# Four blocks of x and K weights, loaded through two DMA queues instead of one

## The edit

The second and the fourth block are issued by ScalarE on its own queue, ahead of the coefficients. SyncE issues the first and the third block, then the V tile and the rest as before. The semaphores and the waits stay as they were.

```diff
         def _(sp):
 
             sp.dma_start(head[:, 0:KT + HEAD], first_d).then_inc(head_in[0], 16)
-            for i in range(1, PAIRS):
-                sp.dma_start(head[:, KT + i * HEAD:KT + (i + 1) * HEAD], head_d[i - 1]).then_inc(head_in[i], 16)
+            sp.dma_start(head[:, KT + 2 * HEAD:KT + 3 * HEAD], head_d[1]).then_inc(head_in[2], 16)
             sp.dma_start(ring[0][:, KT * P:CHUNK], v_tile_d).then_inc(slot_in[0], 16)
...
         @block.scalar
         def _(act):
+            for i in (1, 3):
+                act.dma_start(head[:, KT + i * HEAD:KT + (i + 1) * HEAD], head_d[i - 1]).then_inc(head_in[i], 16)
             act.dma_start(coef[:, :], coef_d).then_inc(coef_in, 16)
```

## What the kernel has to compute

```python
h = rms_norm(x, attn_norm_w)
q, k, v, bg, cg, u = split(h @ w_in)          # 512, 128, 128, 512, 512, 512 columns
q, k = rms_norm(q, q_norm_w), rms_norm(k, k_norm_w)   # per head of 64
attn = sliding_window_attention(q, k, v, sinks)       # window 128
conv = bg * causal_dwconv3(cg * u, conv_mix_w)
mix = concat(rms_norm(attn), rms_norm(conv))          # each with its own gain
x = x + mix @ w_out
h = rms_norm(x, ffn_norm_w)
g, uu = split(causal_dwconv3(h @ w_up, ffn_conv_w))   # 2816 columns each
return x + (silu(g) * uu) @ w_down
```

## The kernel as it stood

| what | value |
|---|---|
| time, median of 3 runs | 184.76 us (184.45 to 185.24) |
| profiled execution | 185.22 us, span 183.4 us on the slowest core |
| TensorE matmul busy | 176.4 us (96%) |
| VectorE busy | 123.0 us (67%) |
| ScalarE busy | 62.6 us (34%) |
| DMA, mean over the span | 275 GB/s, 50.38 MB |
| chain that ended last | TensorE 92%, DMA 4% |

### One profiled run, no edit

One profiled execution on the slowest core, in us unless ns is written; L12 is line 12 of the kernel. 1 busy time (PEld: TensorE's weight loads), 2 busy tenths in 40 slices (PEclk: granted clock), 3 DMA queues, 4 the chain that ended last, 5 costly groups with the idle time before them and its releaser, 6 DMA issues.

```text
span 183.4 us, 3523 instructions; the slowest of 8 cores (181.4 to 183.4 us)
## 1 busy us (share of the span) xinstructions
PE 176.4 (96%) x1361; PEld 165.4 (90%) x1361; DVE 123.0 (67%) x361; ACT 62.6 (34%) x142; POOL 9.5 (5%) x30
## 2 busy tenths in 40 slices
PE   7679999999999999999999999999999999999992
PEld 7458999798899999999999999999999999999981
DVE  0452235898052320899999999888888888888853
ACT  3313333375412234633333333332222333332130
POOL 1000000000020273000000000000000000000000
PEclk9978999999999999999999999999999999999998
DMA  6999999999999399999999999999999999300003
GB/s 174 246 293 349 339 336 345 336 348 343 339 341 334 98 279 275 311 347 341 327 359 343 339 336 352 338 332 325 309 316 327 331 316 314 129 0 0 4 0 114
DMA packets 7935, 50.38 MB, mean 275 GB/s; under 512 B 880, under 2 KB 1264, under 8 KB 2160
## 3 DMA queue, kind: packets, MB, share of 16 engines
q1 hardware_dynamic: 7632, 49.82, 82.3%
q10 hardware_dynamic: 288, 0.35, 0.6%
HBM read 49.64 MB, written 0.52 MB: 274 GB/s over the span
## 4 chain that ended last, share of the span: by engine, by line
PE 92%; DMA 4%; SPq 1%; DVE 0%; issue 0%; DVEq 0%
PE bank L518 70%; PE bank L705 17%; DMA head<-x_and_k 4%; PE bank L554 1%; PE bank L611 1%; PE bank L543 1%; PE bank L718 0%; SPq L306 0%; PE bank L618 0%; PE bank L593 0%; PE bank L567 0%; DVE prob L940 0%; PE bank L655 0%; SPq L304 0%; DVE xg L748 0%
## 5 line engine op out<-in xcount | busy, mean ns | idle before, releaser
L518 PEld LDWEIGHTS bank<-xg,ring 128*128 128x128 f32 x976 | 115.3, 191 | 3.5 <-issue 0.8
L518 PE MATMUL bank<-xg,ring 128*128 128x130 f32 (+2 forms) x976 | 117.6, 278 | 0.0
L921 DVE TENSOR_TENSOR wd_lo<-ring,wd_hi 128x1024 fp32r<-128x1024 f32 x22 | 26.8, 1219 | 3.6 <-ACT wd_hi L484 3.5
L484 ACT ACTIVATE wd_hi<-ring 128x1024 fp32r<-128x1024 f32 x22 | 22.8, 1042 | 0.0
L497 ACT ACTIVATE act_hi<-gated 128x128 fp32r<-128x128 f32 x22 | 6.8, 311 | 36.7 <-DVE gated L930 36.7
L705 PE MATMUL bank<-wd_hi,act_hi 128*128 128x512 f32 x44 | 19.1, 434 | 0.0
L495 ACT ACTIVATE silu_g<-acc_g 128x128 f32<-128x128 f32 x22 | 6.8, 310 | 32.0 <-DVE acc_g L914 32.0
L705 PE MATMUL bank<-wd_hi,act_lo 128*128 128x512 f32 x44 | 17.3, 393 | 0.0
L705 PE MATMUL bank<-wd_lo,act_hi 128*128 128x512 f32 x44 | 17.1, 388 | 0.0
L914 DVE SCALAR_TENSOR_TENSOR acc_u<-z,coef_sb,acc_u 128x128 f32<-128x128 f32 x44 | 15.5, 352 | 1.6
L914 DVE SCALAR_TENSOR_TENSOR acc_g<-z,coef_sb,acc_g 128x128 f32<-128x128 f32 x44 | 15.5, 352 | 1.6
(11 more groups left out here) (127 smaller groups left out, 116.1 us busy)
## 6 DMA issues: line engine op xcount, KB each, us to landing
ring<-weights SPq DMA_DIRECT2D x45, 1024.0 KB, 10.3
head<-x_and_k SPq DMA_DIRECT2D x3, 385.0 KB, 6.6
ring<-v_tile SPq DMA_DIRECT2D x1, 512.0 KB, 9.2
head<-x_and_k_first SPq DMA_DIRECT2D x1, 389.0 KB, 3.6
const_sb<-const SPq DMA_DIRECT2D x1, 256.5 KB, 12.5
out_rows<-prob ACTq DMA_DIRECT2D x1, 256.0 KB, 2.2
out_rows<-prob SPq DMA_DIRECT2D x2, 128.0 KB, 2.1
coef_sb<-coef ACTq DMA_DIRECT2D x1, 86.0 KB, 3.8
```

The costliest lines, as they stand in the source:

```text
L484: act.activation(wd_hi[:, f % RING, :], src[:, (f % 2) * D:(f % 2 + 1) * D], ACT.Copy).then_inc(wd_hi_out, 1)
L518: mm = pe.matmul(out, k_weights(k) if in_head else w[:, (t * KT + k) * P:(t * KT + k + 1) * P], rhs(k), start=k == 0, stop=k == KT - 1)
L921: dve.tensor_tensor(wd_lo[:, f % RING, :], src[:, (f % 2) * D:(f % 2 + 1) * D], wd_hi[:, f % RING, :].bitcast(F32), ALU.subtract).then_inc ...
```

## Forecast, written ahead of the run

The prediction took the start to wait for memory: an earlier last block gives at most about 0.5 us, a higher two-queue rate 0.9 us at about even chance; likeliest saving 0.6 us, so 184.2 us, range 182.9 to 185.3.

## Measured

The kernel now needs 1.0% more time.

The changed kernel took 187.13 us (median of four runs, 185.91 to 215.56), the kernel before 184.88 us on the same chip. In the run of 215.56 us the cores of one die had mean granted clocks of 0.82 to 0.96, and such runs, here and in the experiments, are left out of all ratios and ranges. The other three have a median of 186.94 us and a ratio of 1.0102 to the kernel before, 95% interval 1.0070 to 1.0134. The change made the kernel 1% slower.

The account below looks back on a forecast made before the run.

Parts of the forecast that it names:

- a saving of 0.6 us as the likeliest: At the start: at most about 0.5 us from an earlier last block, more only if two queues raise the rate.
- the fourth block and the V tile set the start: Start: the fourth block ended the chain's transfer at 10.35 us; the V tile, landing at 11.8, bounded the gain.
- the four blocks end as a whole where they did: Loads at the start: at an unchanged engine rate, the blocks end about as before, less 0.3 us for the coefficients.
- work without a gap: TensorE after the last block lands: matmuls follow one another, so what the start saves comes off the end.
- the V tile and the weights being issued 0.9 us earlier: SP's queue: two issues of about 0.45 us fewer ahead of the V tile and weights.
- The rate of two queues: DMA from 4 to 9 us: 300 GB/s in place of about 245 saves 0.9 us; about an even chance.
- The one microsecond at 373 GB/s: DMA rate in one microsecond when both queues had work, taken as a sign of room above 213 to 274 GB/s.
- The slower case that was named: V tile and weights share engines with the fourth block, landing it about 0.8 us later: 185.5 us; slower 0.15.

## Review

### Why the prediction was wrong

The forecast was 184.2 us (182.9 to 185.3), with a saving of 0.6 us as the likeliest. Measured were 187.13 us and a time 1.0102 times that of the kernel before.

**The main cause.** A little over half of the loss is that TensorE runs its first K and V products at the lower clock, because the first block comes later than its products of ones last; the other part goes with the second queue itself, and its cause is open. The second block, on ACT's queue, shares the DMA engines with the first, which then lands 1.3 us later (mean of eight cores from issue to landing, 4.6 to 5.9 us) and on half of the cores at 7.3 to 7.8 us. With ScalarE's queue held back until the first block was there, it took 3.5. TensorE had ended its products of ones by 5.7 us and idled (2.65 us on the slowest core), and on three of those four cores its granted clock then fell from 2.4 to 1.2 GHz: on the slowest, 24 products took 7.14 us, where 8 in 1.98 us at full clock make 5.9 for 24. With 22 products of ones instead of 10 the first block came as late, no core's mean clock was under 0.995, and the time fell from 1.0102 to 1.0045 of that of the kernel before. The same 22 in the kernel before changed nothing (0.9999). With one queue and the first block put behind the second, the loss came back (1.0067), and with 22 products it went (0.9999). A late first block thus costs through the clock, and by these medians that is a little over half of the 1%; the intervals (1.0070 to 1.0134 and 1.0021 to 1.0070) leave the share loose, and it rests on the run times: in the one traced run of the change, its fastest, the start was no later than in the trace before.

**Two ways to the lower clock.** Falling in the idle time is one. The other is that the clock had not come up when the ten products of ones ended: on one core of the change the first block landed at 5.8 us, TensorE idled for only 0.64 us, and 16 K products still took 5.77 us, against 3.64 with the longer row, though the mean clock is listed as 0.997. With 22 products of ones the last of them ran at the faster pace on every core. So the count of cores with a low mean clock misses some, and the longer row of ones acts on both.

The Trainium skill, page "TensorE: Matmul & The Clock Gate", Part 1, says that the lower clock is the default and that activity lifts it; the traces agree, with products of ones that take 421 ns at first and 274 ns later, and 0.50 granted after the idle stretch.

**The step that failed.** The prediction let the fourth block and the V tile set the start, because they ended the chain of the kernel before, and reasoned that the four blocks end as a whole where they did. That was right: the fourth landed at 10.35 us on the slowest core before, and at 1.2 + 9.2 = 10.4 in the change. But it had no term for the first block, and none for the clock. It read a transfer's end, not what TensorE did until then. Ten products of ones end by 5.7 us; they cover a first block that lands by then, and not one at 7.8. The sign stood in a row that the prediction used: on the slowest core before, the last 12 K and V products took 4.53 us, 0.38 each, where they take 0.25 at full clock, and the clock granted there from 12 to 14 us was 0.50. It took them as work without a gap.

The prediction also counted on the V tile and the weights being issued 0.9 us earlier. For the V tile that was no gain to rely on: from the kernel before to the change its mean landing went from 12.3 to 12.0 us, and with 22 products of ones in both from 12.0 to 12.3.

**The rate of two queues.** The forecast gave an even chance that two queues raise the early rate from 245 to 300 GB/s, worth 0.9 us. They did not: 252 against 246 GB/s from 4 to 9 us on the slowest core, 231 against 227 over all cores and 12 us. The one microsecond at 373 GB/s was no evidence of it. The Trainium skill, page "DMA: Bandwidth & Descriptors", section "Issuing engines are not separate DMA queues", says that several issuing engines save only the issue time; these numbers agree.

**The slower case that was named.** It was that the V tile and the weights hold up the fourth block, for 185.5 us. In the change that did not happen. The mechanism is real: with the coefficients put in front on ACT's queue (and 22 products of ones), the fourth block came behind the V tile on every core, at 14.1 us on the slowest, and the kernel took 188.3 to 189.4 us.

**What stays open.** The 0.45% left with TensorE at full clock (about 0.8 us) goes with the second queue, since one queue with a late first block had none of it. In the profiled runs with 22 products about half of it lies at the very end: from VectorE's last addition on the chain to the end of the span, the mean over the cores was 2.73 us in the kernel before and 3.13 in the change. Without the longer row it was 2.77 and 3.00, and 2.73 with one queue, a late first block and 22 products. In between nothing moved: from the sums of the K squares to that addition every core of these runs took 153.65 to 153.68 us. The rest, 0.35 us, lies ahead of those sums. Blocks that land in twos and leave more products behind the last landing, or a V tile at 12.3 us instead of 12.0, were not separated there, and why the last stores take longer was not tried.

### What to carry to other kernels

Splitting a serial start over two queues did not bring the data sooner here; it traded the order of arrival for arrival together, and the engine that could begin with the first piece began later. Before moving a load ask when the first piece lands and what the engine does until then: here an idle TensorE also lost its clock. Check the clock of a stretch by how long its instructions take, as well as by the clock row. Where cores differ, look at the slowest: in the change the cores with a low mean clock took 1.8 us longer than the others, and the slowest core is the kernel's time.

### What the runs showed of the hardware that was not expected

- Two loads that stood first in two queues landed together though their bytes differed. Coefficients of 86 KB in 128 rows landed with a block of 389 KB in 128 rows when both stood first (3.8 and 3.6 us on the slowest core before; 5.1 and 5.0 us with the coefficients in front on ACT's queue and the blocks behind them). The first block took 3.5 us (mean of the cores) with nothing beside it in ACT's queue, 4.6 beside the coefficients and 5.9 beside another block. So a small transfer in a second queue costs less than a block in its place, but more than its bytes suggest. The Trainium skill, page "DMA: Bandwidth & Descriptors", section "Queues, rings and completion order", says that each engine goes round between the queues that have work, a packet at a time; the landings in pairs agree with turns, and no run here shows what one turn holds.
- The first block comes early on one core of each neighbouring pair and late on the other: 3.5 and 5.4 us on cores 0 and 1 before, 6.6 and 5.1 in the change, and so on in all four pairs of both profiles.
- The granted clock of the page reads 1.00 during the products of ones, yet in both profiles, before and after, their median was 421 ns on every core, with 274 ns the shortest on some. Durations tell more there than the clock row. The same holds later: 16 K products took 6.58 us on a core with a listed clock of 1.000 (one queue, first block behind the second), where eight take 1.98 us at full clock.
- The last two stores on SP's queue landed in 1.8 to 2.1 us (median of a core's two) in the kernels with one queue for the blocks, and in 1.9 to 2.5 where ACT's queue took two of them. The cause is not known.
